# Gate projection of a hybrid attention layer: from one plain group and six visits to sixteen half visits

### Which function is being tuned?

```python
h = rms_norm(x, g_in)
proj = h @ w_in
(a_q, a_k, a_v, a_gate, b_cq, b_ckv, b_kr, b_gate, m_q, m_gate) = jnp.split(proj, points, axis=-1)
...
out_a = swa_sink_attention(qa, ka, va, a_sinks) * jax.nn.silu(a_gate)
...
out_b = mla_attention(qb_nope, qb_rope, kb_nope, kb_rope, vb) * jax.nn.silu(b_gate)
...
out_m = memory_cross_attention(qm, km, vm) * jax.nn.silu(m_gate)
mixed = jnp.concatenate([out_a, out_b, out_m], axis=-1)
return x + mixed @ w_o
```

### Which lines change?

The plain gate group is gone. The 2048 gate columns are computed in eight blocks of 256 columns, each visited twice: the first eight half visits take the first four pairs of the contraction, the last eight the other four. Thirteen half visits use seven products for each pair, three (the first two and the ninth) use eight. The results of a first half go to `gate_p` in memory and are read back in the second half, where the scaling, the sigmoid and the product follow. The sums of the weights' blocks move from VectorE to GpSimd, and the stores of the gates from GpSimd's queue to SyncE's. The rotary keys now come behind the last of the five groups, in front of all gates; the normalisation of that group runs beside them.

```diff
-G_KV, G_CQ, G_AQ0, G_AQ1, G_MQ, G_GATE0 = 0, 1, 2, 3, 4, 5
-NGROUP = G_GATE0 + 1
+G_KV, G_CQ, G_AQ0, G_AQ1, G_MQ = 0, 1, 2, 3, 4
+NGROUP = G_MQ + 1
...
-NGV = 6
-CH_MEM = CH_GATE + NGV * CPG
+NGV = 8
+GPV = CPG // 2
+NHV = 2 * NGV
+CH_MEM = CH_GATE + NHV * GPV
...
-NG = 4
-GORDER = ((4, 5, 6, 0, 1, 2, 3, 7),) + (tuple(range(CPG)),) * (NGV - 1)
+NG = GPV
+GATE_PLAIN = (0, 1, NGV)
...
@@ SyncE @@
+            def store_partial(visit, q):
...
+                sp.dma_start(gate_p[2 * visit + q % 2, :, q // 2 * HALF:(q // 2 + 1) * HALF], src
+                             ).then_inc(gate_store[visit, q][0], 16)
+
+            def load_partial(visit):
...
+                for half in range(2):
+                    sp.dma_start(gate_y(visit)[:, 2 * half:2 * half + 2, :], gate_half(gate_p, visit, half)
+                                 ).then_inc(gp_loaded[visit % 2], 16)
...
@@ GpSimd @@
+            for n in range(CH_GATE, CH_MEM):
+                if not by_products(gate_unit(n)[0]):
+                    continue
...
+                pool.wait_ge(w_loaded[n % RAW], 16 * (n // RAW + 1))
+                steps.did(g.tensor_tensor(parts[:, 0:3:2, :], parts[:, 2:4, :], parts[:, 1:3, :], ALU.subtract))
+                steps.settle()
+                steps.did(g.tensor_tensor(t2, w22, t1, ALU.subtract))
+                steps.settle()
+                g.tensor_tensor(t4, w21, t2, ALU.subtract).then_inc(z_made, 1)
...
@@ ScalarE @@
+            def keep_plain(visit):
+
+                for q in range(4):
+                    if q < 3:
+                        act.wait_ge(summed, gate_summed(visit, q))
+                    else:
+                        act.wait_ge(w_used, CH_GATE + GPV * (visit + 1))
+                    b = 4 * visit + q
+                    if b >= 3:
+                        act.wait_ge(*gate_store[divmod(b - 3, 4)])
+                    a.activation(g_part[:, b % 3, :], ps[:, gate_bank[visit, q], :], ACT.Copy).then_inc(p1_kept, 1)
...
@@ VectorE @@
+            def build(u):
+
+                j, x = u % GPV, x_tmp[u]
...
+                do(v.tensor_tensor(x[:], h_hi[:, 2 * u:2 * u + 2, :].bitcast(F32), h_lo[:, 2 * u:2 * u + 2, :].bitcast(F32),
+                                   ALU.add))
...
                 do(v.tensor_tensor(s1, x21, x22, ALU.add))
                 do(v.tensor_tensor(s2, s1, x11, ALU.subtract))
-                v.tensor_tensor(s4, x12, s2, ALU.subtract).then_inc(g_sums, 1)
+                do(v.tensor_tensor(s4, x12, s2, ALU.subtract))
+                v.tensor_tensor(x12, x11, x21, ALU.subtract).then_inc(g_sums, 1)
...
+            def gate_first(visit):
+
+                y = gate_y(visit)
+                dve.wait_ge(p1_kept, kept_before[visit] + 1)
+                dve.wait_ge(gp_loaded[visit % 2], 32 * ((visit - NGV) // 2 + 1))
+                gate_drain(visit, y[:, 0, :], P1, y[:, 0, :])
+                gate_drain(visit, g_part[:, 0, :], P6, g_part[:, 0, :])
+
+            def gate_second(visit):
+
+                at_, y = drained_before[visit], gate_y(visit)
+                a_, b_ = g_part[:, 0, :], g_part[:, 1, :]
+                dve.wait_ge(drained, at_ + D_P6)
+                gate_drain(visit, b_, P5, a_)
+                gate_drain(visit, a_, P7, a_)
+                dve.wait_ge(drained, at_ + D_P5)
+                steps.did(v.tensor_tensor(y[:, 1, :], b_, y[:, 1, :], ALU.add))
+                gate_drain(visit, b_, P7, b_)
+                gate_drain(visit, y[:, 0, :], P2, y[:, 0, :])
                 steps.settle()
...
+                gate_drain(visit, y[:, 1, :], P3, y[:, 1, :])
+
+            def gate_third(visit):
...
+                steps.did(v.tensor_tensor(y[:, 2, :], g_part[:, 0, :], y[:, 2, :], ALU.add))
+                v.tensor_tensor(y[:, 3, :], g_part[:, 1, :], y[:, 3, :], ALU.add).then_inc(drained, 1)
+                steps.settle()
+                gate_drain(visit, y[:, 2, :], P4, y[:, 2, :])
...
+            def gate_scales(visit):
...
+                for half in range(2):
+                    dve.wait_ge(drained, drained_before[visit + 1] - (0 if half or not by_products(visit) else NDRAIN - D_P3))
+                    v.tensor_tensor(y[:, 2 * half:2 * half + 2, :], y[:, 2 * half:2 * half + 2, :],
+                                    rs_half(half).unsqueeze(1).to_broadcast([P, 2, HALF]), ALU.mult).then_inc(g_y, 1)
+
+            def gate_times(visit):
...
+                    v.tensor_tensor(g_sigs[:, both, :], g_sigs[:, both, :], y[:, both, :], ALU.mult).then_inc(g_done, 1)
...
             for n in range(CH_GATE, CH_MEM):
                 visit, i = gate_unit(n)
...
+                if i == GPV - 1 and by_products(visit) and visit >= NGV:
+                    gate_first(visit)
+                if i == 0 and visit == NGV + 1:
+                    gate_plain(NGV)
                 low(n + 1)
...
+                if i == GPV - 1 and by_products(visit):
+                    if visit < NGV:
+                        partial_sums(visit)
+                    else:
+                        gate_second(visit)
+                if i == 0 and visit >= 1 and by_products(visit - 1):
+                    if visit <= NGV:
+                        partial_end(visit - 1)
+                    else:
+                        gate_third(visit - 1)
...
+                if visit == NGV - 1 and i in (1, 2):
+                    build(3 + i)
+                if visit == NGV:
+                    if i == 0:
+                        build(6)
+                        sums_low(4)
+                    elif i == 1:
+                        build(7)
+                        sums_low(5)
+                    elif i == 2:
+                        sums_low(6)
+                        turn_low(4)
+                    else:
+                        sums_low(7)
+                        turn_low(5)
+                        turn_low(6)
+                if visit == NGV + 1 and i == 0:
+                    turn_low(7)
+                if visit > NGV and i == 0:
+                    gate_scales(visit - 1)
+                if visit > NGV and i == 2:
+                    gate_times(visit - 1)
```

More of the change, by code:

```diff
@@ L423, in gate_pair, with by_products @@
         def gate_pair(n):
[L425 to L430, removed]
-        def gate_blocks_to(n):
[L434 to L442, removed]
+            visit, i = gate_unit(n)
+            return visit // NGV * GPV + i
+        def by_products(visit):
+            return visit not in GATE_PLAIN
@@ new lines, in gate_columns, with gate_outputs @@
+        def gate_columns(n):
+            return slice(0, 896) if by_products(gate_unit(n)[0]) else slice(P, 5 * P)
+        def gate_blocks_to(n):
+            return sum(by_products(gate_unit(m)[0]) for m in range(CH_GATE, n + 1))
+        def gate_outputs(visit):
+            return PRODUCTS if by_products(visit) else tuple(range(4))
+        kept_before, summed_before, drained_before = [0], [0], [0]
+        for visit in range(NHV):
+            kept, drains = (1, (7, 9)[visit // NGV]) if by_products(visit) else ((4, 0), (0, 4))[visit // NGV]
+            kept_before.append(kept_before[-1] + kept)
+            drained_before.append(drained_before[-1] + drains)
+            summed_before.append(summed_before[-1] + len(gate_outputs(visit)) - 1)
@@ new lines, in layer @@
+        gate_bank, bank_wait = {}, {}
+        free = [(b, (acc_free, TT * NGROUP)) for b in (4, 5, 6, 7, 2, 3)] + [(b, (kr_raw, 1)) for b in (0, 1)]
+        for visit in range(NHV):
+            for p in gate_outputs(visit):
+                gate_bank[visit, p], bank_wait[visit, p] = free.pop(0)
+            free += [(gate_bank[visit, p], gate_freed(visit, p)) for p in gate_outputs(visit)]
+        gate_store, stores = {}, [0, 0, 0, 0]
+        for visit in range(NHV):
+            last = visit == NHV - 1
+            for q in range(4 if visit < NGV or last else 2):
+                slot = (4 * visit + q) % 3 if visit < 2 else q
+                stores[slot] += 16
+                gate_store[visit, q] = g_stored[slot], stores[slot]
@@ L444, in z_landed, with gate_built @@
+        def gate_built(kind, u):
+            return G_BUILDS.index((kind, u)) + 1
+        gate_y = lambda visit: gy_even if visit >= NGV and visit % 2 == 0 else gy
         def z_landed(c):
@@ L525, in _ @@
                 load_late(n)
+                visit, i = gate_unit(n - 2)
+                if i == 0 and 1 <= visit <= NGV:
+                    for q in (0, 1, 2, 3) if visit <= 2 else (3, 0, 1):
+                        store_partial(visit - 1, q)
+                if i == 1 and 3 <= visit <= NGV:
+                    store_partial(visit - 1, 2)
+                if i == 2 and NGV - 1 <= visit < NHV - 1:
+                    load_partial(visit + 1)
+                if i == 2 and NGV + 1 <= visit < NHV:
+                    store_gates(visit - 1)
                 if n == CH_MEM - RAW:
@@ L807, in _, with evacuate @@
                         natural_square(t)
```

(83 more changed lines are left out.)

502 lines of the change are left out of this document (234 added, 268 removed).

### What does the profiler show before the change?

The page is one execution under the profiler, slowest core; times in us unless marked ns, Lnnn a source line. Parts: engine busy times, 40 slices in busy tenths (PEclk is TensorE's granted clock), DMA queues, the critical chain, the costliest instruction groups (busy, mean ns, idle before and its releaser), DMA issues.

```text
span 1446.5 us, 18335 instructions
## 1 busy us (share of the span) xinstructions
PE 1416.9 (98%) x7026; PEld 1170.8 (81%) x7026; DVE 848.2 (59%) x1271; ACT 525.8 (36%) x932; POOL 273.5 (19%) x300
## 2 busy tenths in 40 slices
PE   9999999999999999999999999889999999999998
PEld 8888888888888877888888887756889788877887
DVE  3433241261534547654555958898788877796666
ACT  4560220313013222222224645797558522232221
POOL 1001000200201010000001114210002255454443
PEclk9999999999999999999999999999999999999999
DMA  9531231112121221222228622442003245554445
GB/s 348 233 107 59 102 103 57 43 44 101 58 101 58 102 81 58 80 80 81 70 62 333 198 77 77 110 142 85 1 26 100 66 167 168 175 167 153 158 158 166
DMA packets 66488, 164.76 MB, mean 114 GB/s; under 512 B 7504, under 2 KB 11600, under 8 KB 65136
## 3 DMA queue, kind: packets, MB, share of 16 engines
q1 hardware_dynamic: 55456, 119.04, 25.5%
q0 software_dynamic: 10816, 44.73, 8.5%
q10 hardware_dynamic: 144, 0.02, 0.0%
HBM read 126.53 MB, written 37.23 MB: 113 GB/s over the span
## 4 chain that ended last, share of the span: by engine, by line
PE 83%; DVE 7%; ACT 6%; issue 2%; POOL 1%; DMA 1%; ACTq 0%; DVEq 0%
PE ps L1950 24%; PE ps L1952 24%; PE ps L1951 24%; ACT a_p L1026 3%; PE ps L2240 2%; PE ps L2201 2%; PE ps L2221 1%; PE ps L2207 1%; DVE z_lo L1822 1%; PE ps L2246 1%; ACT b_pT L1045 1%; DVE ss L1644 1%; PE ps L2204 0%; DVE mixed_lo L1818 0%; DMA z<-in_w_out 0%
## 5 line engine op out<-in xcount | busy, mean ns | idle before, releaser
L771 ACT ACTIVATE w_hi<-w_raw 128x1024 fp32r<-128x1024 f32 (+2 forms) x97 | 89.9, 927 | 461.9 <-PE ps L1952 427.0
L1950 PE MATMUL ps<-w_hi,h_hi 128*128 128x512 f32 x640 | 249.0, 389 | 0.2 <-DVE h_lo L1210 0.2
L1951 PE MATMUL ps<-w_lo,h_hi 128*128 128x512 f32 x640 | 249.0, 389 | 0.0
L1952 PE MATMUL ps<-w_hi,h_lo 128*128 128x512 f32 x640 | 249.0, 389 | 0.0
L1192 DVE TENSOR_TENSOR w_lo<-w_raw,w_hi 128x1024 fp32r<-128x1024 f32 x47 | 57.6, 1225 | 281.8 <-ACT w_hi L771 281.6
L1950 PE MATMUL ps<-h_hi,w_hi 128*128 128x512 f32 x416 | 162.4, 390 | 0.5 <-DVE w_rlo L1184 0.5
L1951 PE MATMUL ps<-h_lo,w_hi 128*128 128x512 f32 x416 | 161.9, 389 | 0.0
L1950 PEld LDWEIGHTS ps<-w_hi,h_hi 128*128 128x128 f32 x640 | 120.1, 188 | 25.5 <-issue 0.4
L1952 PEld LDWEIGHTS ps<-w_hi,h_lo 128*128 128x128 f32 x640 | 120.1, 188 | 24.9
L1951 PEld LDWEIGHTS ps<-w_lo,h_hi 128*128 128x128 f32 x640 | 120.1, 188 | 24.8
L1108 ACT ACTIVATE z_hi<-z 128x896 fp32r<-128x896 f32 x64 | 61.1, 954 | 217.5 <-POOL z L752 177.3
(11 more groups left out here) (336 smaller groups left out, 2801.2 us busy)
## 6 DMA issues: line engine op xcount, KB each, us to landing
w_raw<-in_w SPq DMA_DIRECT2D x65, 512.0 KB, 3.5
z<-in_w_out SPq DMA_DIRECT2D x64, 256.0 KB, 2.6
w_raw<-in_w_gate SPq DMA_DIRECT2D x48, 256.0 KB, 2.6
x_nat<-in_x POOLq DMA_DIRECT2D x8, 1024.0 KB, 8.4
gate_s<-gy POOLq DMA_DIRECT2D x32, 256.0 KB, 2.8
xq<-in_xT SPq DMA_DIRECT2D x32, 256.0 KB, 3.4
y_s<-xq SPq DMA_DIRECT2D x32, 256.0 KB, 2.1
xq<-y_s SPq DMA_DIRECT2D x32, 256.0 KB, 3.4
```

What stands on the lines that cost most here:

```text
L771: a.activation(w_hi[:, n % SPLIT, 0:wide], w_raw[:, n % RAW, 0:wide], ACT.Copy).then_inc(hi_ready, 1)
L1950: mm(out, a_hi, b_hi, start=start, stop=False)
L1951: mm(out, a_hi, b_lo, start=False, stop=False)
L1952: return mm(out, a_lo, b_hi, start=False, stop=stop)
```

### How long did it take before?

| | us |
|---|---|
| median of the runs | 1450.16 |
| lowest and highest of 3 runs | 1446.52, 1450.61 |
| profiled execution, its own time | 1448.77 |
| span of its trace | 1446.5 |
| PE busy in the span | 1416.9 (98%) |
| DVE busy | 848.2 (59%) |
| ACT busy | 525.8 (36%) |
| POOL busy | 273.5 (19%) |

### What happened to the run time?

New time over old: 1.0381, so slower.

| | before | after |
|---|---|---|
| median, us | 1449.59 | 1503.79 |
| lowest and highest of 6 runs, us | 1446.52, 1450.61 | 1502.03, 1507.10 |
| ratio, 95% interval | | 1.0381 (1.0366 to 1.0396) |

The change made the kernel 54 us slower. Half visits are numbered here from 0 to 15, as in the code; the late ones are 8 to 15. Each has four units, 0 to 3, one for each pair of blocks, of some 4.7 us on TensorE.

The account below looks back on a forecast made before the run. The prediction took TensorE to bound the changed stretch: 1450.2 us, less 18.5 for fewer matmuls, plus 9.5 (4.5 late waiting, 3 at the turn, 2 at the start), about 1441 us, range 1431 to 1454.

Parts of the forecast that it names:

- the traffic of the partials: Late half visits: storing and reloading the partial gate results bounds nothing, at 0.25 of the DMA; no time added.
- GpSimd's sums: Among the gates: the weights' sums moved from VectorE to GpSimd run ahead and bound nothing; no time added.
- The saving: Gates on TensorE: 460 products instead of 488, 84 matmuls less at 0.225 us, 18.9 us, taken as 18.5.
- VectorE in the late half visits: 17.5 us of VectorE work fits 18.5 us of TensorE; 0.5 to 1 us waiting in some six visits, 4.5 us.
- slower case: Late half visits: GpSimd lengthens VectorE's instructions, seven waits of 3 us, turns 10 us; about 1463 us, slower 0.14.
- The turn to the second half: Between first and second half: four sums of pairs with their low parts on VectorE cost 3 us.
- The start: Around the third half visit: the first sums and the stored partials cost another 2 us.

### Why was the prediction wrong?

**The main cause.** The kernel became 54 us slower (1503.8 against 1449.6 us), where 1441 us, with 1431 to 1454, was predicted. TensorE did lose 84 matmuls, but it waited for 48.7 us among the gates, and 77 matmuls behind the longer waits ran at the lower clock, for 15 us more. The largest single cause is a burst of transfers that SyncE issues. In the late half visits the load of the next partials and the store of the finished gates, 2 MB, went out right ahead of the weights that TensorE needs two units later (a half visit has four units of some 4.7 us). They also went out late, since SyncE first waited for VectorE's products of the gates, 23.2 us in five waits. Those weights took 7.7 us instead of 2.7, and TensorE stood for 3.9 to 5.0 us in five half visits, 21.5 us in all. Issuing the same bytes as one transfer of 512 KB in each unit (called paced below) brought 1474.8 us, 29 of the 54 us; with it SyncE's wait went too (0.8 us left). Both halves of this matter. With the partials' loads cut to 16 of 128 partitions, and SyncE still waiting for the products, 33.3 us in six waits, the kernel took 1480.9 us. With all bytes issued in one burst, but one unit later, where SyncE hardly waits for the products (0.8 us), it took 1485.7 us.

**The step that failed:** the prediction dismissed in one sentence the traffic of the partials, since the DMA engines were 0.25 busy, and GpSimd's sums, since they run ahead. A mean share did not show the burst: the average in a late window of the changed kernel was still 0.28. What counted was what had been issued ahead of a load with a deadline, and how long it lasted: from the issue at 698.1 us the burst and the weights together needed almost 10 us, against 4.7 us for a unit. No run put the partials and the gates on another engine's queue, so whether the order of this one queue or the sharing of the DMA engines delayed the weights stays open; at the end of the gates, where loads from GpSimd's queue ran beside such a burst, the weights took 11.5 us. GpSimd's sums cannot run ahead of weights that have not landed; they are 1.7 us in the chain behind them. Moving them off VectorE still paid: with transfers paced and the start reordered, the kernel with these sums back on VectorE took 1493.7 us instead of 1466.5. On the order of DMAs the Trainium skill, "DMA: Bandwidth & Descriptors", section "Queues, rings and completion order", says that each DMA engine takes a queue's descriptors in ring order, and that a transfer's completion signal lands only after the engine's earlier writes. The trace fits this: the 256 KB of weights completed 7.7 us after their issue behind 2 MB, and 2.6 us when 512 KB were issued in a unit.

**The saving:** 84 matmuls at 0.225 us, 18.9 us, was right. TensorE executed 84 instructions less, and they start 0.228 us apart in gaps without waits, 19.1 us.

**VectorE in the late half visits:** the prediction made it 17.5 us of work in 18.5, with 0.5 to 1 us of waiting in each of six, 4.5 us. Its rows give something else: the 9.4 us that it read from the output stage hold eleven sums and two low parts (at 1326.47 and 1331.07 us), so two low parts were left and not three, and 84 matmuls at its own 0.225 us are 18.9 us: 16.4 of 18.9. That 17.5 came out close is luck: VectorE was busy for 34.7 of 40 us with 165 matmuls started, an estimate of 17.7 us for the 84 of a half visit, with instructions that were longer beside GpSimd. The waiting exists but was hidden: in the changed kernel VectorE stood idle for 4.42 us ahead of a late low part. With transfers paced and start and end reordered (1459.1 us), seven waits of 0.5 to 1.5 us stood there, 7.0 us in all; with the scalings one unit later as well, at the same time, 4.0 us. Leaving out 504 of 512 columns of the scalings and products in that last kernel, about 4.5 us of VectorE's work in each late half visit, took all of these waits away and brought 1448.2 us, 11 us less. So the waits were 4.0 to 7.0 us where 4.5 was forecast; the rest of the 11 us is, as far as the traces show, in shorter waits at the turn and at the end and in fewer slow matmuls and restarts, which the term did not count. One part of VectorE's load is GpSimd, which the prediction had only in its slower case: with its sums in the same stretch a 1024-column product took 1.62 us, without them 1.22. The Trainium skill, "SBUF — State Buffer", section "Who interferes with whom", says that a VectorE instruction with two SBUF inputs contends with a GpSimd instruction that reads SBUF. The rows agree: those products lengthen, while sums with one operand in PSUM take 0.68 us in both cases.

**The turn to the second half:** 3 us predicted, 5.1 us of waits measured, five of 0.3 to 1.2 us and one of 2.3 us. Moving the low parts of the sums of `x` to later units there changed nothing (1460.2 against 1459.1 us).

**The start:** 2 us predicted, 7.2 us measured in three waits, two of them since a build of the sums of `x`, 4.6 us or more, stood ahead of a low part on VectorE, once after waiting 2.9 us for a store. Moving two builds gave 2 us in the kernel as it was and 8 us once the transfers were paced.

**The end** was not in the sum at all: 14.9 us of waits. Four loads of memory tokens from GpSimd's queue met the partials, and the weights took 11.5 us to land: waits of 7.8 and 0.9 us. The next product started in a bank that is drained late, 6.1 us. Loading the memory tokens one part in a unit and starting their product in banks that are free early, with the loads and VectorE's order behind it changed to suit, gave 7 us.

**The clock** was not in the sum either. After a wait of 4.11 us the granted clock was 0.50 over the next 4.09 us, that is 1.2 instead of 2.4 GHz, and matmuls started 0.43 us apart instead of 0.23. The Trainium skill, "TensorE: Matmul & The Clock Gate", Part 1, lists these two levels as the two states of the clock gate; the rows agree. In the changed kernel this added 15 us to 49 us of waiting.

**The slower case** of the prediction, 1463 us by way of longer VectorE instructions, had the right sign but not this cause. That VectorE's and GpSimd's durations made the long waits does not hold: issuing the transfers one unit later left their work as it was and took 18 us away. VectorE had a part in them by another way, since SyncE waited for its products.

**The account in steps:** 1503.8 us as changed, 1474.8 with paced transfers, 1466.5 with the start reordered, 1459.1 with the end reordered, 1448.2 with the scalings moved and VectorE's work cut, which is the time before (ratio 0.9993, 0.9981 to 1.0005). Even there 10.4 us of waits eat half of the saving among the gates, whose stretch is 5.8 us shorter than before. The stretch behind the gates is 4.2 us longer in its trace (660.7 against 656.5 us); the cause of that stays open.

### What carries over to other kernels?

A load with a deadline can be as late as what was issued in front of it: list, for each unit of work, the bytes issued ahead of its loads and what the issuing engine waits for before them, and put large transfers without a deadline one by one between them. Where an engine feeds the bound engine in every unit, its work has to fit unit by unit, at the durations that it has with its neighbours at work, and not only in the sum. A wait of several microseconds on TensorE can be dearer than it looks: here the lower clock behind the waits added 15 us to 49. And a gain in front of a wait can be lost at that wait, as 8 us were but 2 here, so the largest wait is to be mended first.

### What was not expected of the hardware?

GpSimd's elementwise work lengthened VectorE's products from 1.22 to 1.62 us, and its own 128-column operations took 0.46 us with VectorE idle and up to 1.33 us beside it. A shorter wait was followed by the lower clock as well: after one of 2.83 us the granted clock was 0.60 over the next 4.05 us, mostly the lower of the two levels, and seven matmuls in a row took 0.61 to 0.63 us instead of 0.39.
